# An input block's load issued one block ahead, and the last RMSNorm done per transposed tile

### What does this kernel compute?

```python
def rmsnorm(x, g):
    xf = x.astype(jnp.float32)
    xf = xf * lax.rsqrt(jnp.mean(xf * xf, axis=-1, keepdims=True) + RMS_EPS)
    return (xf * g.astype(jnp.float32)).astype(x.dtype)

def swiglu_half(x, norm_g, w_gate, w_up, w_down):
    u = rmsnorm(x, norm_g)
    return x + 0.5 * ((jax.nn.silu(u @ w_gate) * (u @ w_up)) @ w_down)

def decoder_layer(x, pos, attn_a, attn_b, mem_k, mem_v, ffn1, mix, cross, ffn2):
    h = swiglu_half(x, *ffn1)
    ...   # q, k, v, gates = rmsnorm(h) @ w_in; o_a, o_b: the two attentions; their branches
    h = h + (jax.nn.sigmoid(g_a) * branch_a + jax.nn.sigmoid(g_b) * branch_b) @ w_out
    h = h + cross_attn(h, mem_k, mem_v, *cross)
    h = swiglu_half(h, *ffn2)
    return h, k_a, v_a, k_b, v_b

y_prompt = rmsnorm(hp, final_norm)     # the same for y_sample
```

### What does the change do?

In phase 1 the load of `x` is taken out of `load_x`. The first block's load is issued at the start of the phase; each later block's is issued in the hook of the projection before it, behind the first matmul group that follows the norm. In phase 3 the norm over the whole transposed block is taken out: TensorE transposes `xT` itself, ScalarE squares the transposed tile out of PSUM with a sum along the row, the root and the reciprocal are of one value per row, and one operation of VectorE scales the tile by that value and by the gains, which are loaded once as rows (`grow`).

```diff
-    def load_x(self, src, r0, TB, tag):
-        S = self.S
+    def load_x_dma(self, src, r0, TB):
         nt = TB // 128
         xs = self.xstage
-        S.dma("sp", lambda e: e.dma_start(out=xs[:, 0:nt, :], in_=src[r0:r0 + TB, :].rearrange("(n p) d -> p n d", p=128)),
-              writes=["hT"], sem="xin")
+        self.S.dma("sp", lambda e: e.dma_start(out=xs[:, 0:nt, :], in_=src[r0:r0 + TB, :].rearrange("(n p) d -> p n d", p=128)),
+                   writes=["hT"], sem="xin")
+
+    def load_x(self, src, r0, TB, tag, dma=True):
+        ...
+        if dma:
+            self.load_x_dma(src, r0, TB)
 ...
             for i in range(2):          # hook() in qkv
                 S.op("dve", lambda e, i=i: e.tensor_tensor(out=self.ropet[:, i, 0:TB], in0=self.ropet[:, i, 0:TB], in1=rs[:, 0:TB], op=ALU.mult),
                      reads=["ropet", "rstd"], writes=["ropet"])
+            if self.next_x is not None:
+                self.load_x_dma(*self.next_x)
+                self.next_x = None
 ...
     def phase1(self):
         S = self.S
+        blocks = [(self.xh, t0, TB) for (t0, TB) in HALO_BLOCKS] + [(self.xo, t0, TB) for (t0, TB) in OWN_BLOCKS]
+        self.load_x_dma(*blocks[0])
         for bi, (t0, TB) in enumerate(HALO_BLOCKS):
-            self.load_x(self.xh, t0, TB, "h%d" % bi)
+            self.next_x = blocks[bi + 1]
+            self.load_x(self.xh, t0, TB, "h%d" % bi, dma=False)
 ...                                      # the own blocks likewise
     def carve3(self):
+        self.yjunk = ut[:, 4096:5120]
+        self.grow = qa[:, 5632:7680].bitcast(F32)
+        self.fstat = qa[:, 7680:7696].bitcast(F32)
 ...
     def phase3(self):
+        S.dma("sp", lambda e: e.dma_start(out=self.grow[:, :], in_=self.gfin_d[:, :]), writes=["grow"], sem="c0")
 ...
-            self.rmsnorm(TB, 5, out=self.yT, outkey="hT")
             for t in range(TB // 128):
                 ...
-                        ins = e.transpose(out=ps[:, c * 128:(c + 1) * 128], in_=self.yT[:, c, t * 128:(t + 1) * 128], identity=self.ident[:])
+                        ins = e.transpose(out=ps[:, c * 128:(c + 1) * 128], in_=self.xT[:, c, t * 128:(t + 1) * 128], identity=self.ident[:])
                 ...
-                S.op("pe", tr, reads=["hT", "ident"], writes=[pk])
+                S.op("pe", tr, reads=["xT", "ident"], writes=[pk])
                 i = t % 2
                 st, sk = self.ystg[i], "ystg%d" % i
-                if i == 0:
-                    S.op("dve", lambda e, ps=ps, st=st: e.tensor_copy(out=st[:, :], in_=ps[:, :]), reads=[pk], writes=[sk, "uT"])
-                else:
-                    S.op("act", lambda e, ps=ps, st=st: e.activation(out=st[:, :], in_=ps[:, :], func=AF.Copy), reads=[pk], writes=[sk, "uT"])
+                ss = self.fstat[:, 2 * i:2 * i + 1]
+                fk = "fstat%d" % i
+                S.op("dve", lambda e, ss=ss: e.memset(ss, 0.0), writes=[fk])
+                S.op("act", lambda e, ps=ps, ss=ss: e.activation(out=self.yjunk[:, :], in_=ps[:, :], func=AF.Square, accum_out=ss),
+                     reads=[pk, fk], writes=[fk, "yjunk", "uT"])
+                S.op("act", lambda e, ss=ss: e.activation(out=ss, in_=ss, func=AF.Sqrt, bias=self.epsb[:, 0:1], scale=1.0 / 1024),
+                     reads=[fk, "consts"], writes=[fk])
+                S.op("dve", lambda e, ss=ss: e.reciprocal(out=ss, in_=ss), reads=[fk], writes=[fk])
+                S.op("dve", lambda e, ps=ps, st=st, ss=ss: e.scalar_tensor_tensor(out=st[:, :], in0=ps[:, :], scalar=ss, in1=self.grow[:, :],
+                                                                                op0=ALU.mult, op1=ALU.mult),
+                     reads=[pk, fk, "grow"], writes=[sk, "uT"])
                 r0 = t0 + t * 128
                 S.dma("sp", lambda e, st=st, r0=r0: e.dma_start(out=self.y[r0:r0 + 128, :], in_=st[:, :]), reads=[sk, "uT"], sem="yo%d" % i)
```

More of the change, by code:

```diff
@@ L202, in alloc @@
         self.maskS_d = dt("masks_s", [128, 408], F32)
+        self.gfin_d = dt("gfin_row", [128, 1024], F32)
         self.w = {}
@@ L352, in proj @@
                 epi((g0 // 128) + j, ps, pk)
-    def load_x(self, src, r0, TB, tag):
+    def load_x_dma(self, src, r0, TB):
+        nt = TB // 128
+        xs = self.xstage
+        self.S.dma("sp", lambda e: e.dma_start(out=xs[:, 0:nt, :], in_=src[r0:r0 + TB, :].rearrange("(n p) d -> p n d", p=128)),
+                   writes=["hT"], sem="xin")
+    def load_x(self, src, r0, TB, tag, dma=True):
         S = self.S
@@ L604, in phase1 @@
         for bi, (t0, TB) in enumerate(OWN_BLOCKS):
-            self.load_x(self.xo, t0, TB, "o%d" % bi)
+            self.next_x = blocks[4 + bi + 1] if bi + 1 < len(OWN_BLOCKS) else None
+            self.load_x(self.xo, t0, TB, "o%d" % bi, dma=False)
             self.ffn(TB, "g1", "u1", "d1", self.norm_begin(TB, 0))
@@ L1456, in make_in_maps @@
     sink = f("attn_sink")[0]
+    gfin_row = np.ascontiguousarray(np.broadcast_to(f("final_norm")[None, :], (128, 1024)))
     sinkb = np.ascontiguousarray(np.repeat(sink.reshape(2, 4, 1), 128, axis=2).reshape(2, 512))
@@ L1490, in make_in_maps @@
         m["masks_s"] = MASK_S
+        m["gfin_row"] = gfin_row
         sl = slice(c * 16, (c + 1) * 16)
```

### Where does the old version spend its time?

One profiled execution on the slowest core, in us unless ns is written; L12 is line 12 of the kernel. 1 busy time (PEld: TensorE's weight loads), 2 busy tenths in 40 slices (PEclk: granted clock), 3 DMA queues, 4 the chain that ended last, 5 costly groups with the idle time before them and its releaser, 6 DMA issues.

```text
span 4031.2 us, 42845 instructions; the slowest of 8 cores (3993.9 to 4031.2 us)
## 1 busy us (share of the span) xinstructions
PE 2876.1 (71%) x15510; PEld 1427.8 (35%) x15725; DVE 1760.7 (44%) x2463; ACT 781.8 (19%) x971; POOL 117.1 (3%) x123
## 2 busy tenths in 40 slices
PE   5768779696887869867665467476756856857496
PEld 2333334342433335411342266322222322324353
DVE  3243535244534344479344555245225525524352
ACT  2021211211212121122221033122021212212210
POOL 1100000000000000000000011001100000000000
PEclk8889889898998989965555555587877978978698
DMA  9943333347333433310000499676952422322531
GB/s 170 203 129 131 126 131 127 111 149 193 130 131 129 148 118 130 109 25 1 6 1 0 49 139 141 125 146 115 188 142 74 145 87 81 127 109 74 94 107 62
DMA packets 243760, 443.50 MB, mean 110 GB/s; under 512 B 14817, under 2 KB 191457, under 8 KB 212706
## 3 DMA queue, kind: packets, MB, share of 16 engines
q1 hardware_dynamic: 73202, 342.95, 23.9%
q0 software_dynamic: 170352, 97.79, 19.6%
HBM read 460.23 MB, written 78.25 MB: 134 GB/s over the span
## 4 chain that ended last, share of the span: by engine, by line
PE 55%; DVE 18%; DMA 14%; ACT 7%; issue 6%; DVEq 0%; SPq 0%; ACTq 0%; POOL 0%; POOLq 0%
PE ps L345 22%; PE ps L452 20%; DVE arena L433 2%; DVE arena L411 2%; DMA arena<-w_g 2%; ACT arena L408 2%; PE ps L428 1%; DVE arena L1021 1%; DMA QB<-w_g 1%; DMA arena<-w_d 1%; DVE arena L1222 1%; DVE arena L721 1%; DMA QA<-w_d 1%; DMA arena<-xh 1%; PE ps L996 1%
## 5 line engine op out<-in xcount | busy, mean ns | idle before, releaser
L452 PE MATMUL ps<-arena 128*128 128x512 bf16 (+1 forms) x3100 | 668.6, 376 | 118.6 <-DVE arena L411 62.0
L345 PE MATMUL ps<-arena 128*128 128x512 bf16 (+1 forms) x2907 | 614.7, 371 | 123.7 <-DVE arena L411 52.6
L452 PEld LDWEIGHTS ps<-arena 128*128 128x128 bf16 x3168 | 302.9, 101 | 481.2 <-issue 177.8
L345 PE MATMUL ps<-arena,QB 128*128 128x512 bf16 (+2 forms) x1571 | 340.0, 377 | 149.4 <-DVE arena L411 68.7
L345 PEld LDWEIGHTS ps<-arena 128*128 128x128 bf16 x2960 | 279.4, 101 | 449.4 <-issue 176.3
L465 ACT ACTIVATE arena<-arena 128x512 f32<-128x512 f32 (+1 forms) x264 | 170.9, 647 | 795.1 <-DVE arena L463 794.9
L466 DVE TENSOR_TENSOR arena<-arena 128x512 f32<-128x512 f32 (+1 forms) x264 | 188.8, 715 | 239.2 <-ACT arena L465 239.2
L452 PE MATMUL ps<-arena,QB 128*128 128x512 bf16 (+1 forms) x1191 | 246.4, 367 | 58.4 <-DMA QB<-w_u 21.3
L345 PEld LDWEIGHTS ps<-arena,QB 128*128 128x128 bf16 x1600 | 154.5, 105 | 329.5 <-issue 204.1
L473 DVE SCALAR_TENSOR_TENSOR arena<-ps,arena 128x512 f32<-128x512 f32 (+1 forms) x96 | 68.5, 714 | 458.4 <-PE ps L345 458.4
L463 DVE TENSOR_TENSOR arena<-ps,arena 128x512 f32<-128x512 f32 (+1 forms) x264 | 188.2, 713 | 178.1 <-PE ps L452 176.4
(11 more groups left out here) (214 smaller groups left out, 2868.1 us busy)
## 6 DMA issues: line engine op xcount, KB each, us to landing
arena<-wscr SPq DMA_DIRECT2D x103, 1024.0 KB, 4.8
arena<-wscr SPq DMA_DIRECT2D x28, 1408.0 KB, 6.3
QB<-wscr SPq DMA_DIRECT2D x36, 1024.0 KB, 5.0
wscr<-arena SPq DMA_DIRECT2D x18, 1024.0 KB, 5.7
QA<-wscr SPq DMA_DIRECT2D x18, 1024.0 KB, 5.0
arena<-cdk POOLq DMA_DIRECT2D x16, 1024.0 KB, 16.1
arena<-cdv POOLq DMA_DIRECT2D x16, 1024.0 KB, 11.9
wscr<-QB SPq DMA_DIRECT2D x13, 1024.0 KB, 5.5
```

The lines of the kernel that those rows point to most:

```text
L345: ins = e.matmul(ps[:, a:a + n], lhsT=wv[:, k, j * 128:(j + 1) * 128], rhs=act[:, k, a:a + n], start=(k == 0), stop=(k == KC - 1))
L452: ins = e.matmul(ps[:, a:a + n], lhsT=wv[:, k, j * 128:(j + 1) * 128], rhs=self.uT[:, k, a:a + n], start=(k == 0), stop=(k == 7))
```

### How long did it take before?

| what | value |
|---|---|
| time, median of 2 runs | 4153.37 us (4139.53 to 4167.21) |
| the profiled execution's own time | 4032.72 us |
| span of its slowest core (8 cores: 3993.9 to 4031.2) | 4031.2 us |
| TensorE matmul busy | 2876.1 us, 71% of the span |
| VectorE busy | 1760.7 us, 44% |
| ScalarE busy | 781.8 us, 19% |
| chain that ended last | PE 55%, DVE 18%, DMA 14%, ACT 7%, issue 6% |
| mean granted TensorE clock, per core | 0.793 to 0.796 |

### What was expected?

The prediction took a serial chain with TensorE idle, not any engine, to bound the changed parts. Savings of 63 us in phase 1 and 46 us in phase 3, together 109 of 4153 us, gave 4040 us, range 3915 to 4090.

### Faster or slower?

Faster: a run takes 3.3% less time than it did.

The kernel after is faster. The median went from 4059.03 us (10 runs, 4031.41 to 4284.52) to 4035.77 us (11 runs, 3909.09 to 4212.80), and the ratio of after to before is 0.9666 (95% interval 0.9634 to 0.9698). The two medians lie closer together than that because in some executions of either kernel the four cores of one die run at a lower clock and take longer; the ratio leaves those out, and so does the median core, by which the experiments are compared too: the median, over all dies with a mean granted clock of 0.79 or more, of the median span of a die's four cores. The median core took 4017.9 us in the kernel before, as run along with the experiments (4014.5 us with the last of them), and 3898.0 us in the kernel after, 120 us less.

The account below looks back on a forecast made before the run.

Parts of the forecast that it names:

- Seven of eight waits go, 9 us each, 63 us.: Phase 1, block starts: TensorE's waits for x go in all but the first block, about 9 us each, 63 us.
- the tail of the block before: Phase 1: part of each wait for x was the previous block's tail and stays, so 63 us counted of 76.
- A higher clock behind a shorter wait, counted as nothing.: TensorE: a shorter idle may leave its clock higher; nothing was counted for that.
- 11 us for a block's end, 13 for the last, 46 in all.: Phase 3, block ends: 23.5 us against 34.8, so 11 us saved, about 13 for the last, 46 in all.
- the serial part of each tile: Phase 3: a square (about 1.0 us) and three small steps (0.8 us) join each tile's chain, about 5.7 us a tile.
- The way to slower, a late weight load and tiles of 12 us.: Phases 1, 3: x load delays weights 10 us in seven blocks, a tile takes 12 us; 4215 us, chance 0.03.

### Why was the prediction right, and where it was off?

**The main cause.** The kernel is faster mostly because in phase 1 TensorE no longer waits for the next input block. Before, seven of the eight blocks began with TensorE idle for 6.6 to 13.0 us, 66.9 us in all on core 2, the slowest core of the profile before; after, those waits are zero. With this half alone the kernel took 0.9811 of the time before (76 us). The other half, the norm per transposed tile, took 41 us off a core's median span when it was run alone. Both together took 120 us off that span; by the slowest core, which the metric counts, the ratio was 0.9666 (0.9634 to 0.9698), 122 to 148 us of 4033, and the profiled execution's span fell by 124 us.

**"Seven of eight waits go, 9 us each, 63 us."** Right in kind, 4 us too small, by two slips that nearly cancel. The forecast shared the halo blocks' 41.7 us evenly; the first block alone had 19.4 us of them, so the seven waits were 66.9 us and not 76. It then took 13 us off for the tail of the block before, which was not needed: the list counts TensorE's idle time, and all of it went. Phase 1 in fact ended 81 us sooner on core 2.

**A higher clock behind a shorter wait, counted as nothing.** This is the term that was mis-sized most. The transposes at the start of those seven blocks took 40.7 us before and 26.5 us after on core 2; in the block looked at they ran at a granted clock of 0.56 behind the wait and run at 1.00 now. With the wait left in place and TensorE kept busy through it, six blocks took 8.9 us less on core 2 (a median of 5.6 over the eight cores), against 69.6 us (66.8) with the early load, and a core's median span was some 10 us shorter. About 10 us for seven blocks should have stood in the sum; that is an estimate from these runs, whose spread is as large.

**"11 us for a block's end, 13 for the last, 46 in all."** Right, almost term by term. The first store came 6.0 us after the last sum (6.4 forecast), a tile then took 6.05 us (5.7 forecast), and the end of a 512-row block took 10.7 us less, that of the last one 12.8 us less: some 45 us on core 2, and 41 us off a core's median span with this half alone. The reason given, that the serial part of each tile takes back half of the norm, also held: with the wait for the store before taken away, a tile took 3.3 us and a core's median span fell by another 30 us.

**The way to slower, a late weight load and tiles of 12 us.** The early load of `x` did not hold up the weights behind it. On core 2, from the second block of phase 1 on, TensorE waited once for a weight load, before and after (waiting line, what it waited for, us, times, longest):

```profile
PE ps L345 <- DMA arena<-wscr: 2.6, 1, 2.6
PE ps L347 <- DMA arena<-wscr: 2.5, 1, 2.5
```

A tile took 6.05 us and not 12.

**The predicted time.** 4040 us against a median of 4035.77 is closer than the reasoning deserves. The forecast took 109 us (2.6%) off a base of 4153 us, two runs; ten runs of before have a median of 4059 us. The 4035.77 us is one of the longer executions that the ratio leaves out; of the six that it compares five took 3909 to 3912 us, under the range's lower end of 3915, and one 3923. So that the median fell beside 4040 is luck. The direction and the mechanism were right, the gain of 109 us was under-counted (120 us by a core's median span, 122 to 148 by the ratio), and the base was too high.

**What stays open.** The two halves sum to 117 us of a core's median span and the whole to 120, so nothing is left to explain there. Moving the load of `x` to GpSimd's queue without moving it in the program gave 0.9839 (0.9820 to 0.9857), a little less than the early load. Some 6 us of that lag are in the fifth block of phase 1, the first of a core's own rows, where TensorE waited 5.2 to 7.7 us for a weight load; why it is late was not tested.

### What carries over to other kernels?

Where an engine waits for a load at the start of each block, look first at what stands ahead of the load in its queue: here the memory was free some 67 us before its use, and only the in-order work of the issuing engine (weight loads that wait for their buffers, 47.9 us ahead of one such load, and stores that wait for their data, 24.9 us) held the load; a word that moved it to another queue gave most of the gain. Count in full the idle time that a list of waits names, with the lower clock behind it as a small term of its own. And when work is fused into a tile's loop, ask which wait makes the tiles serial: here a dependency key shared by all stores kept 2.7 us in each tile that the fusion could have saved.

### What did the runs show of the hardware that was not expected?

Fp32 transposes of 128 by 128 came at 0.11 us each at a granted clock of 1.00 (32 in 3.66 us) and at 0.20 us behind a wait of 11 us, at 0.56 (32 in 6.40 us). With 44 matmuls of 512 columns put into that wait they took 3.68 us, at 1.00.

A square out of PSUM with a sum along the row cost ScalarE 1.02 us for 128 by 1024, the same as a copy of that size, and 0.19 us more to read the sum out. It needed no table load between the roots: after one load of 1.28 us in a block, squares and roots took turns without another.
